# Long convolution: one inverse table, crossed halves on VectorE and POOL, and the filter in time in f32r

## The diff under test

The inverse uses one table. VectorE multiplies a tile by H's real part into `prod`, and each half by H's imaginary part into the other half of `crossed` (three instructions for a tile); POOL adds `crossed` to `prod`, and TensorE waits for the sum. The filter in time is made for both orders at once, from the last hidden layer (`layer`: its f32r part and the rest of it, in the two halves of the partitions) and from w3 split in two f32r parts, so two passes for each tile half; it is made in unit 0 alone. The order of the tiles changes: f_outer stands between the x_inner tiles, f_rows (and in_time in unit 0) before the inverses, f_inner between the inverses, and nothing of the filter behind `back`. ScalarE takes all of f_outer and half of f_inner. The last group makes no filter ahead. The diff, cut:

```diff
 F_TILES = N2 // 4
+W_TILES = N2 // 2
 HALF_P = P // 2
-NORM_AFTER = 2
+NORM_AFTER = 4
...
+def inner_pairs(u, norm):
+    tiles = []
+    for t in range(Q_TILES):
+        tiles += [(u, "inverse", t)] if u != "P" else []
+        tiles += [(u, "f_inner", t)]
+        tiles += [(u, "norm", norm)] if norm is not None and t == NORM_AFTER else []
+    return tiles
 def filter_outer_tiles(u):
     return [(u, "f_outer", t) for t in range(S_TILES)]
-def filter_inner_tiles(u):
+def inner_and_outer(o):
     tiles = []
-    for t in range(Q_TILES + 1):
-        tiles += [(u, "f_rows", t)] if t < Q_TILES else []
-        tiles += [(u, "f_inner", t - 1)] if t else []
+    for t in range(Q_TILES):
+        tiles += [(o, "x_inner", t)]
+        tiles += filter_outer_tiles(o)[S_TILES * t // (Q_TILES - 1):S_TILES * (t + 1) // (Q_TILES - 1)]
     return tiles
+def in_time_tiles(u):
+    return [(u, "in_time", t) for t in range(W_TILES)]
+def filter_rows_tiles(u):
+    return [(u, "f_rows", t) for t in range(Q_TILES)]
 def prologue_tiles():
     turn = [("P", "turn", t) for t in range(F_TILES)]
-    return filter_start("P") + turn + [("P", "norm", 0)] + filter_outer_tiles("P") + filter_inner_tiles("P")
-def unit_tiles(o, more):
+    start = in_time_tiles("P") + turn + [("P", "norm", 0)] + filter_outer_tiles("P") + [("P", "norm", 1)]
+    return start + filter_rows_tiles("P") + inner_pairs("P", None)
+def unit_tiles(o, ahead):
+    more = ahead or o == 0
     tiles = [(o, "x_outer", t) for t in range(S_TILES)]
     tiles += [(o, "turn", t) for t in range(F_TILES)] if more else []
     tiles += [(o, "x_rows", t) for t in range(Q_TILES)]
-    tiles += filter_start(o) if more else []
-    for t in range(Q_TILES + 1):
-        tiles += [(o, "x_inner", t)] if t < Q_TILES else []
-        tiles += [(o, "inverse", t - 1)] if t else []
-        tiles += [(o, "norm", 0)] if more and t == NORM_AFTER else []
-    tiles += filter_outer_tiles(o) if more else []
+    if more:
+        tiles += inner_and_outer(o) + filter_rows_tiles(o)
+        tiles += in_time_tiles(o) if ahead and o == 0 else []
+        tiles += inner_pairs(o, 0 if ahead else None)
+    else:
+        tiles += [(o, "x_inner", t) for t in range(Q_TILES)]
+        tiles += [(o, "inverse", t) for t in range(Q_TILES)]
     for t in range(F_TILES + 1):
         tiles += [(o, "back_rows", 2 * t + r) for r in range(2)] if t < F_TILES else []
         tiles += [(o, "back", t - 1)] if t else []
-    return tiles + (filter_inner_tiles(o) if more else [])
+    return tiles
...
 def taker(tile):
     _, stage, t = tile
-    if stage in ("in_time", "x_inner", "back", "f_inner"):
+    if stage in ("in_time", "x_inner", "back"):
         return "dve"
-    if stage in ("x_outer", "f_outer", "turn", "x_rows") and t % 2:
+    if stage in ("x_outer", "turn", "x_rows", "f_inner") and t % 2:
         return "dve"
     return "act"
...
+            def add_crossed(g, o):
+                for t in range(Q_TILES):
+                    wait_taken(pool, g, (o, "x_inner", t))
+                    cut = prod[:, 4 * t:4 * t + 4, :]
+                    pool.tensor_tensor(cut, cut, crossed[:, t % 2], ALU.add).then_inc(added, 1)
+            def body(g):
+                add_crossed(g, 0)
+                wait_count(pool, gates_in, g, 32, 32)
                 pool.tensor_tensor(x2[:, :], x2[:, :], zh[:, :], ALU.mult).then_inc(gated, 1)
+                add_crossed(g, 1)
...
-            def in_time(g, u, o):
-                for t in range(F_TILES):
-                    dst = by_four[wait_bank(g, (u, "in_time", t))]
-                    for i in range(2):
-                        mm = pe.matmul(dst[:, 2 * i:2 * i + 2, :], hidden[:, 2 * t + i:HALF_T:N2 // 2],
-                                       w3[:, o, :, :].rearrange("k e c -> k (e c)"), start=True, stop=True)
+            def in_time(g, u):
+                for t in range(W_TILES):
+                    dst = bank[wait_bank(g, (u, "in_time", t))]
+                    cut = slice(t * P, (t + 1) * P)
+                    for e in range(2):
+                        to = dst[:, e * 2 * P:(e + 1) * 2 * P]
+                        pe.matmul(to, layer[:, e, cut], w3_hi[:, :], start=True, stop=False)
+                        mm = pe.matmul(to, layer[:, e, cut], w3_lo[:, :], start=False, stop=True)
                     mm.then_inc(summed, 1)
...
+            def inverse(g, o, t):
+                wait_count(pe, added, g, 2 * Q_TILES, o * Q_TILES + t + 1)
+                dst = by_four[wait_bank(g, (o, "inverse", t))]
+                for i in range(4):
+                    q = 4 * t + i
+                    mm = pe.matmul(dst[:, i, :], prod[:, q, :], tables[:, 1, q, :], start=True, stop=True)
+                mm.then_inc(summed, 1)
...
-                    wait_count(pe, group_in, g, 48, 48 + 48 * o)
-                    in_time(g, o, 1 - o)
-                def inverse(t):
-                    wait_taken(pe, g, (o, "x_inner", t))
-                    dst = by_four[wait_bank(g, (o, "inverse", t))]
-                    for i in range(4):
-                        q = 4 * t + i
-                        for part in range(2):
-                            mm = pe.matmul(dst[:, i, :], prod[:, t % 2, part, i, :], tables[:, 1 + part, q, :],
-                                           start=(part == 0), stop=(part == 1))
-                    mm.then_inc(summed, 1)
-                for t in range(Q_TILES):
-                    wait_taken(pe, g, (o, "x_rows", t))
-                    dst = by_four[wait_bank(g, (o, "x_inner", t))]
-                    for i in range(4):
-                        mm = pe.matmul(dst[:, i, :], tables[:, 0, 4 * t + i, :], A2[:, 4 * t + i, :],
-                                       start=True, stop=True)
-                    mm.then_inc(summed, 1)
-                    if t:
-                        inverse(t - 1)
-                    if more and t == NORM_AFTER:
-                        norm(g, o, o + 1)
-                inverse(Q_TILES - 1)
-                if more:
-                    filter_outer(g, o, o + 1)
+                    for _, stage, t in inner_and_outer(o):
+                        if stage == "x_inner":
+                            inner_tile(g, o, "x_inner", "x_rows", A2, t)
+                        else:
+                            if t == 0:
+                                wait_count(pe, f_ready, g, 2, o + 2)
+                            outer_tile(g, (o, "f_outer", t), f[:, 1 - o], t)
+                    filter_rows(g, o)
+                    if ahead and o == 0:
+                        wait_count(pe, w3_low, g, 1, 2)
+                        in_time(g, o)
+                    for t in range(Q_TILES):
+                        inverse(g, o, t)
+                        inner_tile(g, o, "f_inner", "f_rows", A2f, t)
+                        if ahead and t == NORM_AFTER:
+                            norm(g, o, 0, o + 2)
+                else:
+                    for t in range(Q_TILES):
+                        inner_tile(g, o, "x_inner", "x_rows", A2, t)
+                    for t in range(Q_TILES):
+                        inverse(g, o, t)
...
+            def take_spectrum(g, u, t):
+                if t % 2 == 0:
+                    take(g, (u, "f_inner", t), spectrum[:, 4 * t:4 * t + 4, :])
+            for e in range(2):
+                high = slice(e * HALF_P, (e + 1) * HALF_P)
+                act.copy(layer[high, e, :], hidden[high, :]).then_inc(layer_hi, 1)
+            high_w3(0, 1)
...
+                    take_outer(g, o, "f_outer", Bf, 1)
+                    if ahead and o == 0:
+                        high_w3(g, 2)
+                    take_filter_rows(g, o)
+                if ahead:
+                    square(g, o, o, Bf)
                 for t in range(Q_TILES):
-                    src = by_four[wait_filled(act, g, (o, "inverse", t))]
-                    act.copy(Bi[:, :, 4 * t:4 * t + 4, :],
-                             src.rearrange("p q (m j) -> p m q j", j=4)).then_inc(taken["act"], 1)
-                    if more and t == NORM_AFTER - 1:
-                        root(g, o)
-                if more:
-                    take_outer(g, o, "f_outer", Bf)
+                    take_inverse(g, o, t)
+                    if more:
+                        take_spectrum(g, o, t)
+                    if ahead and t == NORM_AFTER:
+                        root(g, o, 0)
...
+            dve.wait_ge(layer_hi, 2)
+            for e in range(2):
+                high, low = (slice(h * HALF_P, (h + 1) * HALF_P) for h in (e, 1 - e))
+                dve.tensor_tensor(layer[low, e, :], hidden[high, :], layer[high, e, :].bitcast(F32), ALU.subtract)\
+                   .then_inc(layer_lo, 1)
...
+            def products(g, o, t):
+                wait_count(dve, spread_in[t], g, 2 * 64, 64 * (o + 1))
+                if t >= 2:
+                    wait_count(dve, added, g, 2 * Q_TILES, o * Q_TILES + t - 1)
```

(217 more changed lines are left out.)

88 lines of the change are left out of this document (42 added, 46 removed).

## The computation

```python
def implicit_filters(L, w1, b1, freq, w2, b2, w3):
    ...
    hdn = jnp.sin(f32(freq[1]) * (hdn @ f32(w2) + f32(b2)))
    filt = (hdn @ f32(w3)).reshape(L, HYENA_ORDER, D_HYENA)
    offset = jnp.abs(pos - L // 2) / (L / 2)
    ...
    filt = filt * jnp.exp(-offset[:, None, None] * rates)
    return filt * lax.rsqrt(jnp.sum(filt * filt, axis=0, keepdims=True) + RMS_EPS)

def fft_long_conv(u, h, bias):
    L = u.shape[1]
    n = 2 * L
    uf = jnp.fft.rfft(u, n=n, axis=1)
    hf = jnp.fft.rfft(h, n=n, axis=0)
    y = jnp.fft.irfft(uf * hf[None], n=n, axis=1)[:, L // 2: L // 2 + L]
    return y + u * bias

def hyena_mixer(u_hy, zh, rows, conv_w, conv_b, filt, fbias):
    ...
    z = x1 * fft_long_conv(v, filt[:, 0], fb[0])
    y = x2 * fft_long_conv(z, filt[:, 1], fb[1])
    return y * jax.nn.silu(zh.astype(jnp.float32))
```

## Where the time went without the edit

| what | before |
|---|---|
| median of 3 runs | 1784.0 us (1782.85 to 1785.91) |
| profiled execution, its own time | 1780.67 us |
| its span in the trace | 1778.9 us |
| PE / PEld busy | 1651.3 / 1427.3 us |
| DVE / ACT / POOL busy | 740.1 / 635.6 / 236.9 us |
| mean granted TensorE clock | 0.97 |

### One profiled run, no edit

The page is one execution under the profiler, slowest core; times in us unless marked ns, Lnnn a source line. Parts: engine busy times, 40 slices in busy tenths (PEclk is TensorE's granted clock), DMA queues, the critical chain, the costliest instruction groups (busy, mean ns, idle before and its releaser), DMA issues. The chain is left out here.

```text
span 1778.9 us, 24162 instructions
## 1 busy us (share of the span) xinstructions
PE 1651.3 (93%) x9270; PEld 1427.3 (80%) x9270; DVE 740.1 (42%) x1125; ACT 635.6 (36%) x1302; POOL 236.9 (13%) x247
## 2 busy tenths in 40 slices
PE   6599999999999999999987999989999674999997
PEld 2588888888888888888867899888998664888886
DVE  0653420233333330101005566646765255766663
ACT  1785212333222221311103343433444254544551
POOL 0551000000000000000001001001010002655652
PEclk9799999999999999999998999999999787999999
DMA  6431521221221222221128235433353365667661
GB/s 250 147 121 60 193 75 58 73 72 71 72 77 70 82 76 77 75 74 42 53 76 269 75 79 173 118 85 113 95 143 72 127 206 152 180 183 205 191 185 66
DMA packets 134408, 205.03 MB, mean 115 GB/s; under 512 B 12619, under 2 KB 84993, under 8 KB 126886
## 3 DMA queue, kind: packets, MB, share of 16 engines
q1 hardware_dynamic: 134310, 203.67, 36.4%
HBM read 125.60 MB, written 52.86 MB: 100 GB/s over the span
## 5 line engine op out<-in xcount | busy, mean ns | idle before, releaser
L440 PE MATMUL bank<-h_hi,w_hi 128*128 128x512 f32 (+1 forms) x840 | 324.7, 387 | 0.0
L442 PE MATMUL bank<-h_hi,w_lo 128*128 128x512 f32 (+1 forms) x840 | 323.1, 385 | 0.0
L441 PE MATMUL bank<-h_lo,w_hi 128*128 128x512 f32 (+1 forms) x840 | 323.0, 384 | 0.0
L440 PEld LDWEIGHTS bank<-h_hi,w_hi 128*128 128x128 f32 x840 | 158.4, 189 | 31.3 <-issue 0.2
L441 PEld LDWEIGHTS bank<-h_lo,w_hi 128*128 128x128 f32 x840 | 158.3, 189 | 31.0 <-issue 0.2
L442 PEld LDWEIGHTS bank<-h_hi,w_lo 128*128 128x128 f32 x840 | 158.2, 188 | 31.1
L440 PE MATMUL bank<-w_hi,h_hi 128*128 128x512 f32 (+1 forms) x448 | 164.5, 367 | 0.0
L441 PE MATMUL bank<-w_lo,h_hi 128*128 128x512 f32 (+1 forms) x448 | 164.1, 366 | 0.0
L442 PE MATMUL bank<-w_hi,h_lo 128*128 128x512 f32 (+1 forms) x448 | 164.1, 366 | 0.0
L796 DVE SCALAR_TENSOR_TENSOR work<-work,coef 128x504 f32<-128x504 f32 (+1 forms) x84 | 61.3, 730 | 246.3 <-ACT work L596 246.3
L586 ACT ACTIVATE work<-bank 128x512 f32<-128x512 f32 (+1 forms) x72 | 40.4, 562 | 299.2 <-PE bank L442 299.2
(11 more groups left out here) (208 smaller groups left out, 2798.6 us busy)
## 6 DMA issues: line engine op xcount, KB each, us to landing
H<-spectrum SPq DMA_DIRECT2D x192, 128.0 KB, 2.4
stage<-in_w_in SPq DMA_DIRECT2D x18, 1024.0 KB, 5.4
s_qhy<-work SPq DMA_DIRECT2D x64, 256.0 KB, 2.2
stage<-in_w_mod SPq DMA_DIRECT2D x12, 1024.0 KB, 5.0
kq<-s_k SPq DMA_DIRECT2D x34, 256.0 KB, 4.5
v<-s_v SPq DMA_DIRECT2D x34, 256.0 KB, 5.2
xin<-s_qhy SPq DMA_DIRECT2D x8, 1024.0 KB, 6.5
mb<-s_rows SPq DMA_DIRECT2D x32, 256.0 KB, 5.8
```

Of the source, the lines that this page charges most:

```text
L440: pe.matmul(out, lhs[0], rhs[0], start=(k == 0), stop=False)
L441: pe.matmul(out, lhs[0], rhs[1], start=False, stop=False)
L442: return pe.matmul(out, lhs[1], rhs[0], start=False, stop=(k == KD - 1))
```

## Measured

Run time went down by 3.7%.

| what | before | after |
|---|---|---|
| median of 4 runs | 1784.26 us (1782.85 to 1785.91) | 1717.96 us (1716.91 to 1720.36) |
| ratio, 95% interval | | 0.963 (0.9615 to 0.9644) |
| span of the profiled execution | 1778.9 us | 1718.6 us |
| PE / PEld busy | 1651.3 / 1427.3 us | 1592.6 / 1371.4 us |
| DVE / ACT / POOL busy | 740.1 / 635.6 / 236.9 us | 739.3 / 670.4 / 299.4 us |

In the traces the eight units take 69.05 us less and the prologue 2.0 more, so the convolutions end 67.1 us earlier. (The spans differ by 60.3 us only, because the last stage, which the change does not touch, took 376.8 us in the one profiled execution and 383.5 in the other. The medians, 66.3 us apart, agree with the 67.1.)

The account below looks back on a forecast made before the run. The prediction took TensorE to bound the long convolution. Savings of 69 us less 20 us for the last unit, prologue and new waits leave 49, giving 1735 us, between 1724 and 1758.

Parts of the forecast that it names:

- The savings that it did name: In the long convolution: halved inverse matmuls 46.8 us, first-inverse waits 4.5, filter in time 18; together 69 us.
- TensorE is the bound there: Long convolution, about 925 to 1410 us: TensorE busy 54.73 of 55.6 us a unit, so work leaving its queue saves time.
- The inverse's halved matmuls: Inverse: dropping the second table halves matmuls that take 93.6 us in all, saving 46.8 us.
- I had set off 4 of its 6 us: Last unit: 4 us taken off the saving, as no filter work there covers the chain to the inverse.
- The filter in time for both orders at once: Filter in time: 32 matmuls of 256 columns serve both orders in 3.7 us, 15 for four groups instead of 33, saving 18.
- The wait at the first inverse: First inverse of each of eight units: TensorE's wait of 0.56 us goes, saving 4.5 us.
- New waits at sum of squares, square and spectrum: Filter steps now ahead of other takes: waits there cost 10 us.
- A longer prologue: Prologue: weighing both orders and splitting operands costs 6 us.
- The loop's jump: Where TensorE's loop over groups jumps back: the prediction names no cost there.
- The strongest way to the other side: Inverse: POOL's adds beside VectorE take 4.5 us each, costing 63 us over eight units, ending near 1798 us; slower 0.06.

## Afterwards

### Why the prediction was right on the cause and wrong on the size

The main cause is that TensorE's queue bounded the convolutions and lost matmuls, while the new order hid all the work that VectorE and POOL took over. Halving the inverse is worth 38.4 us of the measured 66.3: with every inverse matmul issued twice in the new order, and TensorE's loop written out so that it never jumps back, the kernel took 1754.66 us, 27.9 less than before. And it is the order that makes this a gain: the kernel before with the one-table inverse alone, in the old order of tiles, took 1843.10 us, 60.5 more than before. (The filter in time, 13.8 us by the traces, and the change of which engine takes a tile out also lie between these two kernels; they were not tested apart.)

Two steps of the forecast failed, and both made it too slow; the time came out 6 us below the range. It charged 10 us for new waits of TensorE, at the filter's sum of squares, square and spectrum, and none of them came. And it put the jump of TensorE's loop at nothing, where the change won 8.7 us: without these the time would have been 1726.7 us, inside the range. The savings that it did name were taken too high, 69 us where 56 were measured (38.4, 13.8 and 3.9), so errors of both signs cancelled in part. That the miss is only 17 us is luck in that sense.

- **TensorE is the bound there: right.** It is busy 44.70 of 44.82 us in a unit after, 54.73 of 55.60 before.
- **The inverse's halved matmuls, 46.8 us: too high.** I divided the busy time of the group by its count, 0.122 us. That is not what one costs: the end of each run of matmuls overlaps the start of the next and is counted twice (a run of eight shows 1.06 us, and the next starts after 0.89). The distance from tile to tile gives 0.1115 us; 48 instructions fewer are 5.35 us a unit, 37.5 us in seven units. The last unit, without filter work between the products and the inverse, saved nothing (37.66 us before and after); I had set off 4 of its 6 us.
- **The filter in time for both orders at once, 18 us: too high.** A batch for both orders takes 3.94 us, near the 3.7 that I worked out. But in the loop seven batches of 3.94 us became three, with 2.0 us of waits for the split of w3: 13.8 us. The eighth batch is the prologue's, where the clock was low.
- **The wait at the first inverse, 4.5 us: right in seven units.** It went (0.56 us a unit, 3.9 in seven); in the last unit others took its place.
- **New waits at sum of squares, square and spectrum, 10 us: failed.** I took these off because they now sit ahead of other takes, and TensorE has no wait of that kind in any unit. As I read the order, a bank is asked for again only eight tiles later and the tiles ahead of it are TensorE's own work. I charged for an order on the other engines without asking which wait of TensorE it would make later.
- **A longer prologue, 6 us: too high.** It grew by 2.0 us.
- **The loop's jump, put at nothing: failed, 8.4 us by the trace.** Before, one of the eight units took 63.7 us instead of 55.3, with TensorE idle for "issue" and running slowly afterwards. Writing out TensorE's loop in the kernel before, nothing else, makes it 8.7 us faster, and no idle time is left there. A pass of that loop was seven blocks of code of 16 KB, reloaded in the second pass; the change took 96 matmul instructions and their weight loads out of a group, a pass became six blocks, and the second pass loads none. I read one unit's rows and took the others to be like it.
- **Also unseen: transposes and matmuls of the filter no longer alternate.** f_rows and f_inner took 8.53 us when mixed tile by tile with a wait for ScalarE, and take 8.01 apart (2.65 and 5.36): 3.6 us in seven units. Part of it is lost again, as f_rows now starts about 0.3 us later in each, behind ScalarE's takes of f_outer.
- **The strongest way to the other side, POOL's adds at 4.5 us each beside VectorE and an inverse that waits for them: it did not come.** The add took 1.28 us beside VectorE's products, and in the unit read sums were ready 7 to 9 us ahead of their inverse. VectorE's products came to 2.13 us a tile instead of 1.9, which the margin swallowed.

The sum closes about as well as the runs can tell: 38.4 for the inverse and 8.7 for the jump, both measured by runs, leave 19.2 of the 66.3 us; by the traces 13.8 for the filter in time, 3.9 for the first waits and 3.6 for the filter's rows, less 2.0 for the prologue, are 19.3. That these meet within 0.1 us is chance, as the two runs leave some 4 us either way and small terms are not in the list (norm with the wait ahead of it takes 0.22 us of TensorE instead of 0.58, and f_rows the 0.3 us). The smaller terms are read from the traces and were not tested one by one.

### What to carry to other kernels

Where one engine's queue is the bound, price the change by the distance between its instructions, and then look for what stands between each handed-over product and its use: the same halved inverse won 38 us where some 8 us of other TensorE work stood in between, and the kernel lost 60 us where only the next x_inner tile (0.9 us) did. Compare all units of a loop, not one: the pass that was longer than its twins, with "issue" ahead of it, showed a cost of the loop itself. Here fewer instructions in the loop, or the loop written out, each took that cost away.

### What the runs showed of the hardware

- TensorE's loop jumped back free of charge over six blocks of 16 KB and not over seven. With as many matmuls as before in the new order the stall was 2.0 us instead of 8.4; there 32 matmuls (3.7 us) stood ahead of the jump with no wait in between, and before only 16 (2.0 us). In the trace with the 32 a block starts to load at 1180.4 us, while they still run (to about 1181.2), and before only 0.8 us behind the 16. So the longer run of queued work seems to cover part of the fetch; no run tested it.
- POOL and VectorE slowed each other in these rows only when VectorE read two SBUF operands. In the kernel with the one-table inverse in the old order, timelines of VectorE (a scaling that reads two SBUF operands, and the add of a row) and of POOL (the first of the adds ran beside VectorE's reciprocal, the other beside the scaling):

```profile
1003.52 1.23 DVE L2123 TENSOR_TENSOR f<-f,total 128x1024 f32<-128x1024 f32 x1
1004.76 1.25 DVE L2131 TENSOR_TENSOR f<-f,fb 1x128 f32<-1x128 f32 x1
```

```profile
996.64 1.27 POOL L1856 TENSOR_TENSOR prod<-prod,crossed 128x512 f32<-128x512 f32 x1 [0.86 <-DVE crossed L2165]
...
1003.57 2.30 POOL L1856 TENSOR_TENSOR prod<-prod,crossed 128x512 f32<-128x512 f32 x1 [1.08 <-DVE crossed L2165]
```

  Beside the scaling the same add took 2.30 us, and an add of one row on VectorE took 1.25 us that took 0.28 in the kernel before. The Trainium skill, VectorE: DVE Perf Modes, section Two Vector instructions with no wait between them, says that the second of two SBUF operands of a VectorE instruction goes through a read interface shared with GpSimd; these rows agree, and the changed kernel's order keeps POOL's adds beside the products, which have one operand in PSUM.
- In the kernel before, VectorE's products of full tiles started 0.60 us apart (four in 2.48 us, 0.69 each); the three of the change, which alternate between partition halves, start 0.70 us apart. The Trainium skill, VectorE: DVE Perf Modes, section Two Vector instructions with no wait between them, gives a model by which an instruction whose input or output starts in another group of 32 partitions than that of the one before it starts only when the earlier ones have finished; the 0.70 us agree with it, though no run changes the halves alone.
